# Turning the prompt's expert slots as quarter rows, and an earlier token turn and weight split for the first expert

**Profiler page.** How to read it: one execution, slowest core, us unless ns; L and a number is a source line. 1 busy time by engine, 2 the same in 40 slices (tenths; PEclk the granted TensorE clock), 3 DMA queues, 4 the chain that set the end, 5 groups by cost and what they waited for, 6 DMA issues and landing times.

```text
span 2947.1 us, 45083 instructions
## 1 busy us (share of the span) xinstructions
PE 2648.2 (90%) x16875; PEld 2312.4 (78%) x16875; DVE 1726.1 (59%) x2295; ACT 1131.5 (38%) x1580; POOL 349.9 (12%) x209
## 2 busy tenths in 40 slices
PE   6997689973999279999999999999999999999990
PEld 4543345543888269999999999999999999999990
DVE  4599646686333755655656556556556556556543
ACT  4100375552222034444444444444444444444333
POOL 0017122220000000110110110110110101101100
PEclk8998899996999579999999999999999999999995
DMA  5000021124544045856756766666667558567537
GB/s 163 21 15 7 0 81 32 32 73 131 164 142 144 6 131 167 216 133 181 207 145 177 191 155 184 172 163 189 161 162 207 145 166 217 132 181 208 146 103 272
DMA packets 620281, 406.84 MB, mean 138 GB/s; under 512 B 16240, under 2 KB 595056, under 8 KB 619120
## 3 DMA queue, kind: packets, MB, share of 16 engines
q1 hardware_dynamic: 605552, 366.96, 43.6%
q0 software_dynamic: 14592, 37.76, 5.7%
HBM read 348.04 MB, written 56.62 MB: 137 GB/s over the span
## 4 chain that ended last, share of the span: by engine, by line
PE 81%; DVE 11%; ACT 2%; issue 2%; DMA 2%; POOL 0%; DVEq 0%; ACTq 0%; SPq 0%; POOLq 0%
PE ps L1162 38%; PE ps L1179 20%; PE ps L953 8%; DVE rows L1279 7%; PE ps L1023 7%; PE ps L1129 2%; PE ps L907 1%; DMA y<-fin_y 1%; PE ps L1040 1%; PE ps L928 1%; PE ps L1138 1%; PE ps L941 1%; ACT rows L776 1%; DVE fin_y L1211 0%; PE ps L1115 0%
## 5 line engine op out<-in xcount | busy, mean ns | idle before, releaser
L1162 PE MATMUL ps<-x_h,w_l 128*128 128x288 f32 x2816 | 837.0, 297 | 7.0 <-issue 7.0
L1162 PE MATMUL ps<-x_l,w_h 128*128 128x288 f32 x2816 | 831.8, 295 | 0.0
L1162 PE MATMUL ps<-x_h,w_h 128*128 128x288 f32 x2816 | 829.1, 294 | 0.0
L1513 DVE TENSOR_TENSOR w_l<-raw,w_h 128x1024 fp32r<-128x1024 f32 (+1 forms) x480 | 638.2, 1330 | 282.0 <-ACT w_h L844 281.7
L844 ACT ACTIVATE w_h<-raw 128x1024 fp32r<-128x1024 f32 (+1 forms) x480 | 547.8, 1145 | 239.4 <-PE ps L1162 230.4
L1162 PEld LDWEIGHTS ps<-x_h,w_l 128*128 128x128 f32 x2816 | 528.7, 188 | 10.3 <-issue 10.3
L1162 PEld LDWEIGHTS ps<-x_h,w_h 128*128 128x128 f32 x2816 | 531.5, 189 | 0.0
L1162 PEld LDWEIGHTS ps<-x_l,w_h 128*128 128x128 f32 x2816 | 529.8, 188 | 0.0
L1179 PE MATMUL ps<-h_h,w_l 128*128 128x288 f32 x1408 | 427.4, 304 | 0.0
L1179 PE MATMUL ps<-h_l,w_h 128*128 128x288 f32 x1408 | 415.7, 295 | 0.0
L1179 PE MATMUL ps<-h_h,w_h 128*128 128x288 f32 x1408 | 415.7, 295 | 0.0
(11 more groups left out here) (218 smaller groups left out, 2788.7 us busy)
## 6 DMA issues: line engine op xcount, KB each, us to landing
raw<-w_gate SPq DMA_DIRECT2D x176, 512.0 KB, 4.3
raw<-w_up SPq DMA_DIRECT2D x176, 512.0 KB, 4.1
raw<-w_down SPq DMA_DIRECT2D x128, 704.0 KB, 6.2
n_x<-x SPq DMA_DIRECT2D x18, 512.0 KB, 4.2
mix_in<-mixed SPq DMA_DIRECT2D x18, 512.0 KB, 4.9
s_x<-x SPq DMA_DIRECT2D x18, 512.0 KB, 5.6
resid<-s_r SPq DMA_DIRECT2D x18, 512.0 KB, 3.2
tokens<-s_h SPq DMA_DIRECT2D x18, 512.0 KB, 5.3
```

The source lines that it names most:

```text
L1162: ins = e.matmul(ps[:, bank, 0:SLOTS], lhs(k), rhs[:, k, :], start=m == 1, stop=m == 3 * KD)
L1513: e.tensor_tensor(w_l[:, m % SPLIT, 0:k * P], raw[:, m % RAW, 0:k * P], w_h[:, m % SPLIT, 0:k * P].bitcast(F32), ALU.subtract).then_inc(lo ...
```

**Old kernel.**

- median of three runs: 2952.08 us (2950.86 to 2953.16)
- the profiled execution's own time: 2948.92 us
- its span, first to last instruction: 2947.1 us
- PE busy, share of the span: 2648.2 us, 90%
- DVE busy: 1726.1 us, 59%
- ACT busy: 1131.5 us, 38%
- POOL busy: 349.9 us, 12%
- mean granted TensorE clock: 0.947

**Reference program.**

```python
def expert_choice_ffn(x, router_w, wg, wu, wd):
    ...
    aff = jax.nn.softmax((xt @ router_w).astype(jnp.float32), axis=-1)
    cap = max(1, CAPACITY_FACTOR * n // N_EXPERTS)
    gate, idx = lax.top_k(aff.T, cap)
    xe = xt[idx]
    h = jax.nn.silu(jnp.einsum('ecd,edf->ecf', xe, wg)) * jnp.einsum('ecd,edf->ecf', xe, wu)
    ye = jnp.einsum('ecf,efd->ecd', h, wd) * gate[..., None].astype(x.dtype)
    out = jnp.zeros((n, D), x.dtype).at[idx.reshape(-1)].add(ye.reshape(-1, D))
    ...
```

**Patch.** It does three things. (1) The prompt's 32 slots are gathered not as 32 rows of 1024 numbers but as 128 rows of 256 numbers: partition 32r+n gets quarter r of slot n's token. One 128x128 transpose of columns 128k to 128k+127 (k = 0 or 1) then yields the blocks k, 2+k, 4+k and 6+k of all 32 slots at once. `x_turn` issues this transpose for k = 0 and 1 only, ahead of the two for the sample; the transposes of 32 rows go. ACT and DVE take the four strips of 32 columns with one further instruction each for k = 0 and 1, and their other instructions have 256 columns instead of 288. `read_list` computes the quarter rows' indices with one more small instruction. (2) For the first expert the eight turns go to eight different PSUM banks, and PE waits for nothing between them. (3) For the first expert DVE's subtractions of chunks 0 and 1 move ahead of the wait for the ranks of the equal scores, that of chunk 2 ahead of the wait for the ranks of the chosen, and that of chunk 3 behind `read_list(0)`.

```diff
+        token_parts = tokens.rearrange("t (c n) -> (t c) n", n=D // PARTS)
...
         def x_bank(nx, k):
-            return 0 if isinstance(nx, int) and nx == 0 and k % 2 else 4
+            return k if isinstance(nx, int) and nx == 0 else 4
+
+        def prompt_ps(nx, k):
+            return ps[:, x_bank(nx, k), CAP_S:CAP_S + P].rearrange("p (r n) -> p r n", n=CAP_P)
+
+        def x_prompt(x_part, k):
+            return x_part[:, k:KD:2, CAP_S:SLOTS]
...
-                for b in range(3):
-                    n = P if b < 2 else CAP_P
-                    e.indirect_dma_start(gathered[0:n, b, :], None, tokens,
-                                         bass.IndirectOffsetOnAxis(ap=idx_next[0:n, b:b + 1], axis=0)
+                for b in range(2):
+                    e.indirect_dma_start(gathered[:, b, :], None, tokens,
+                                         bass.IndirectOffsetOnAxis(ap=idx_next[:, b:b + 1], axis=0)
                                          ).then_inc(x_got, 16)
+                e.indirect_dma_start(gathered[:, 2, 0:D // PARTS], None, token_parts,
+                                     bass.IndirectOffsetOnAxis(ap=idx_next[:, 2:3], axis=0)
+                                     ).then_inc(x_got, 16)
...
             def x_high(nx, k):
                 e.wait_ge(x_tr, KD * nx + k + 1)
-                e.activation(x_h[:, k, :], ps[:, x_bank(nx, k), 0:SLOTS], ACT.Copy).then_inc(xh_done, 1)
+                if k < 2:
+                    e.activation(x_prompt(x_h, k), prompt_ps(nx, k), ACT.Copy)
+                e.activation(x_h[:, k, 0:CAP_S], ps[:, x_bank(nx, k), 0:CAP_S], ACT.Copy).then_inc(xh_done, 1)
...
-                elif isinstance(nx, int) and nx == 0:
-                    wait(e, xl_done, k - 1)
-                else:
+                elif nx > 0:
                     e.wait_ge(xl_done, KD * nx + k)
-                for b in range(3):
-                    n = P if b < 2 else CAP_P
-                    ins = e.transpose(ps[:, x_bank(nx, k), b * P:b * P + n], gathered[0:n, b, k * P:(k + 1) * P],
-                                      cst[0:n, C_IDENT:C_IDENT + n])
+                if k < 2:
+                    e.transpose(ps[:, x_bank(nx, k), CAP_S:CAP_S + P], gathered[:, 2, k * P:(k + 1) * P], ident)
+                for b in range(2):
+                    ins = e.transpose(ps[:, x_bank(nx, k), b * P:(b + 1) * P],
+                                      gathered[:, b, k * P:(k + 1) * P], ident)
                 ins.then_inc(x_tr, 1)
...
+            low(0, 0)
+            low(0, 1)
             e.wait_ge(rk_in, 4)
             e.wait_ge(rk_out, 1)
...
             e.tensor_tensor(chosen[:], chosen[:], over[:], ALU.add).then_inc(rk_in, 1)
+            low(0, 2)
             e.wait_ge(rk_out, 2)
...
-                step.link(e.scalar_tensor_tensor(out=idx_next[:], in0=list_sb[:, :, 0], scalar=float(P),
-                                                 in1=list_sb[:, :, 1], op0=ALU.mult, op1=ALU.add))
+                step.link(e.scalar_tensor_tensor(out=idx_next[:, 0:2], in0=list_sb[:, 0:2, 0], scalar=float(P),
+                                                 in1=list_sb[:, 0:2, 1], op0=ALU.mult, op1=ALU.add))
+                step.done(e.scalar_tensor_tensor(out=idx_next[:, 2:3], in0=list_tok[:], scalar=float(PARTS),
+                                                 in1=cst[:, C_PART:C_PART + 1], op0=ALU.mult, op1=ALU.add))
...
             def x_low(nx, k):
                 e.wait_ge(xh_done, KD * nx + k + 1)
-                e.tensor_tensor(x_l[:, k, :], ps[:, x_bank(nx, k), 0:SLOTS], x_h[:, k, :].bitcast(F32), ALU.subtract
-                                ).then_inc(xl_done, 1)
+                if k < 2:
+                    e.tensor_tensor(x_prompt(x_l, k), prompt_ps(nx, k), x_prompt(x_h, k).bitcast(F32), ALU.subtract)
+                e.tensor_tensor(x_l[:, k, 0:CAP_S], ps[:, x_bank(nx, k), 0:CAP_S],
+                                x_h[:, k, 0:CAP_S].bitcast(F32), ALU.subtract).then_inc(xl_done, 1)
...
             one_hots(0)
-            for m in range(AHEAD):
-                low(0, m)
             read_list(0)
+            low(0, 3)
             for k in range(KD):
                 x_low(0, k)
```

More of the change, by code:

```diff
@@ L1491, in _, with low @@
             compare(same, ALU.is_equal, rk_in, lim)
+            def low(ex, m):
+                e.wait_ge(hi_done, CHUNKS * ex + m + 1)
+                k = KD if m % CHUNKS < 2 * KF else KF
+                e.tensor_tensor(w_l[:, m % SPLIT, 0:k * P], raw[:, m % RAW, 0:k * P],
+                                w_h[:, m % SPLIT, 0:k * P].bitcast(F32), ALU.subtract).then_inc(lo_done, 1)
+            low(0, 0)
+            low(0, 1)
             e.wait_ge(rk_in, 4)
@@ L1507, in _ @@
             step.link(e.tensor_scalar(slot_of[:], slot_of[:], -1.0, None, ALU.add))
[L1510 to L1514, removed]
             def one_hots(nx):
@@ L1593, in _ @@
             with e.Fori(0, E - 1) as ex:
-                step.enter(ex, KF + 7)
+                step.enter(ex, KF + 8)
                 dve_expert(ex, False)
```

**After the run.** New time over old: 0.9836, so faster.

The changed kernel takes 2903.16 us (median of four runs, 2901.41 to 2903.57), the kernel before 2952.62 beside it: a ratio of 0.9836, 95% interval 0.9823 to 0.9848. That is 49.5 us less. Forecast were 2904, and 48.2 us less.

A forecast was written before the change was run, and what follows sets the result against it. PE, busy 90% of the span, was taken as the bound. 41.1 us from the loop plus 7.1 from the first expert made 48.2 off 2952.08, giving 2903.9, forecast 2904; range 2898 to 2912, widened to 2897 to 2914.

The forecast's parts named there:

- token turn, k = 2 to 7 / 0 and 1: PE's transposes of tokens in the down chunks: 0.59 us each before, saving 0.37 (k = 2 to 7) or 0.26 (0 and 1).
- the loop: Token turns in down chunks, 15 times: 2.74 us an expert, 41.1 us saved in all, ends 36 and 42.
- list read earlier: First expert's preparation: with three subtractions moved away, DVE reads the list at about 1036.7, 3.25 us earlier.
- gather to first turn: First expert's gather: earlier weight loads and smaller pieces might each shift it by tenths, counted as 0 (-0.5 to +0.7).
- first turn to first matmul: First expert: 18 full transposes in one piece take 5.4 us instead of 8.58, 3.2 less (2.5 to 3.5).
- the clock: First expert's half-clock matmuls: denser transposes might raise TensorE's clock earlier, giving 0.8 us of a possible 0 to 2.7.
- first expert: Preparation, turns and TensorE's clock for the first expert together: 3.25 - 0.2 + 3.2 + 0.8 = 7.1 us saved.
- The main term: Down chunks: removing 32-row transposes, priced at 0.37 us against 0.11 for full ones, saves 41.1 us.
- The second rival: Down chunks: only the gap ahead of the short transpose goes, the following chunk stays 0.20 longer; 2928 us, chance 5%.
- the first: Rival on token turns: short transposes are not what costs, only the number counts; loop saves 9.9, 2935 us; chance 6%.
- The third rival: x_high and x_low, k = 0 and 1: strided strip instructions become a new wait, 2979 us at 6 us; chance 2%.
- Turn 7: Last token turn, which the next expert's first matmul waits for: ACT's copy starts some 0.3 earlier, gaining nearly 0.37 us.

The follow-up runs named there:

- the same count of full transposes: The kernel before, with the prompt's slots gathered four times over into 128 rows and turned by full transposes, 24 an expert as before: 2923.97 us.
- two banks: The changed kernel with the first expert's turns on two banks with their waits again: 2907.48 us, ratio 0.9848.

**Why the prediction was right.**

| step | forecast | trace |
|---|---|---|
| token turn, k = 2 to 7 / 0 and 1 | 0.22 / 0.33, nothing behind | 0.22 / 0.33, chunks of 4.38 to 4.41 |
| an expert | 2.74 less | 2.58 less |
| the loop | 41.1 | 15 x 2.58 = 38.7 |
| list read earlier | 3.25 | 4.40 - 1.11 = 3.29 |
| index and third gather | 0.2 back | 0.08 back between list and first gather; third gather 0.95 instead of 0.87, inside the next row |
| gather to first turn | 0 (-0.5 to 0.7) | 0.62 |
| first turn to first matmul | 8.58 to 5.4 | 8.58 to 5.06: 3.52 |
| the clock | 0.8 of 0 to 2.7 | 2.45 |
| first expert | 7.1 | 3.29 - 0.08 + 0.62 + 3.52 + 2.45 = 9.8 |
| sum | 48.2 | 48.5 |

The main term was right in its mechanism, and the kernel with the same count of full transposes shows it. Its working from the chain (0.39 plus the 0.20 behind, against 0.22 for two full ones) was what mattered: from 0.39 against 0.22 alone the loop would have been put at 15 x (6 x 0.17 + 2 x 0.06) = 17. The second rival fell with each chunk of 4.38 to 4.41 behind a token turn, and so did the first, with the same count of full transposes. The rule that stood with it, of the Trainium skill, TensorE: Matmul & The Clock Gate, LDWEIGHTS (loading the stationary operand), holds for the loads themselves: those of 32, 64 and 128 rows last 0.13 to 0.14 in these traces. But the time is lost ahead of them and in the full instructions behind, where the rule says nothing. The third rival did not appear: between the turns of the changed kernel's down chunks the chain never leaves PE.

Two terms were mis-sized and offset each other: the loop came out 2.4 us under its forecast and the first expert 2.7 over it. That the sum is so close is in part luck. **Turn 7** gains less than "nearly 0.37". In the changed kernel's timeline:

```profile
1163.42 0.42 DVE L1596 COPY yT<-ps 128x256 f32<-128x256 f32 x1 [1.89 <-PE ps L1189]
...
1163.77 0.38 ACT L860 ACTIVATE x_h<-ps 128x256 fp32r<-128x256 f32 x1 [3.50 <-PE ps L1139]
...
1164.71 0.37 PE L1172 MATMUL ps<-x_h,w_l 128*128 128x288 f32 x1 [0.17 <-issue]
```

The ACT copy starts 0.35 after yT's copy, before 0.52: 0.17 sooner and not 0.3; the matmul comes 1.29 after the start of yT's instead of 1.52, a gain of 0.23. That explains 0.14 of the 0.16 an expert. **The clock** gave back nearly all that it could, where I took 0.8. My reason for taking so little, that the turns are dense for only 4 us, did not hold: with just these turns the clock rose. From the first matmul to the first gather for the third expert pass 1216.89 - 1053.44 = 163.45 us in the changed kernel and 1226.92 - 1058.44 = 168.48 before; of these 5.03 one loop's 2.58 is taken, and 2.45 are left. The half-clock time before was 5.4 us, which bounded it at 2.7. The Trainium skill's statement (TensorE: Matmul & The Clock Gate, Part 4: PE-mode transpose) that the full clock does not engage for transposes is not what these runs show: the clock rose when PE had run nothing but 18 transposes for 4 us., on which I leaned, bear less. There the clock record of the kernel before says 1.00 from 8 to 19 us, also where eight transposes take 1.94, 1.97 and 1.75 us, and 0.50 from 20 us, where eight take 1.97 again; record and durations disagree, so the rise is shown by the first expert's turns alone. A third term, the gather's 0.62, was counted at 0 in a range that held it; by the spread of 7.40 to 7.88 above, a part of it is chance of the traced run.

A reason given for the turns was incomplete. I wrote that PE waits for DVE after every second turn, and the run with only the first expert's parts shows that without these waits PE's own 24 transposes still take 6.92 us. From first turn to first matmul, taking away the waits alone gave 0.6, full transposes alone 0.9 (7.72 with two banks), both together 3.5; and the clock was up at the first matmul with both only.

The profiled executions differ by 45.3 us (2948.92 and 2903.57). The changed one lost 2.35 us ahead of any change and 0.85 behind the last expert's last down chunk (76.39 us to the end instead of 75.54), where nothing was changed; without these the traces differ by 48.5, as the table adds up. The medians differ by 49.5, as the traced execution of before lies 3.7 under its median and that of the change 0.4 over its own.

**What to carry to other kernels.**

Take the price of a small instruction in a bound stream from the whole stretch, with what it does to the work behind it; the token turn's own row had 0.39 of its 0.59 us here. Data that is too short for a full transpose is better laid out as more rows of less (or repeated) so that every transpose has all 128 rows; if short ones are needed, put them side by side. Where an engine waits and is slow for another reason too, taking one away shows little until the other is gone.

**What was not expected of the hardware.**

A transpose of 32 or 64 rows among full ones costs PE 0.32 to 0.37 us against 0.11, and a second one beside it 0.06. A transpose of 128 rows and 32 columns costs 0.11, no more than a full one. With eighteen full transposes in one piece TensorE's clock rose from 1.2 to 2.4 GHz ahead of the first matmul, in all eight traces that have them, and in none of the five others.
